# Expert stage of a two-layer decoder trunk: experts computed in interleaved pairs

**Trace summary.** One profiled execution on the slowest core, in us unless ns is written; L12 is line 12 of the kernel. 1 busy time (PEld: TensorE's weight loads), 2 busy tenths in 40 slices (PEclk: granted clock), 3 DMA queues, 4 the chain that ended last, 5 costly groups with the idle time before them and its releaser, 6 DMA issues.

```text
span 1274.4 us, 22674 instructions
## 1 busy us (share of the span) xinstructions
PE 1197.9 (94%) x8908; PEld 939.3 (74%) x8909; DVE 685.6 (54%) x1339; ACT 452.7 (36%) x611; POOL 570.7 (45%) x263
## 2 busy tenths in 40 slices
PE   4999999999999999999989999999999899999995
PEld 1999998999987555555558989999999665555552
DVE  2385888554137534443443769893448555343435
ACT  1644334446515111221253442534664131121211
POOL 0998967679930000000037979778899100000000
PEclk9999999999999999999989999999999899999998
DMA  9876675656759999999658557644564699989994
GB/s 372 321 270 247 245 283 200 246 217 260 262 194 425 426 423 427 428 428 429 241 203 351 195 212 286 240 154 176 192 241 170 237 423 418 426 330 427 428 428 177
DMA packets 30588, 384.22 MB, mean 301 GB/s; under 512 B 4592, under 2 KB 4976, under 8 KB 7088
## 3 DMA queue, kind: packets, MB, share of 16 engines
q1 hardware_dynamic: 28528, 371.88, 72.3%
q0 software_dynamic: 1984, 11.27, 2.3%
HBM read 382.09 MB, written 1.05 MB: 301 GB/s over the span
## 4 chain that ended last, share of the span: by engine, by line
PE 83%; DMA 7%; DVE 6%; ACT 2%; issue 1%; POOL 1%; SPq 0%; DVEq 0%; ACTq 0%
PE bank L1546 41%; PE bank L1758 17%; PE bank L1782 9%; PE bank L1543 7%; DMA ring<-in_w 4%; DMA ring<-in_w_in 3%; PE bank L1724 2%; PE bank L1519 2%; DVE bank L964 2%; PE bank L1710 1%; ACT shared L856 1%; PE bank L1770 1%; PE bank L1507 1%; PE bank L1664 1%; PE bank L1795 1%
## 5 line engine op out<-in xcount | busy, mean ns | idle before, releaser
L574 POOL TENSOR_TENSOR w_lo<-ring,w_hi 128x1024 fp32r<-128x1024 f32 x224 | 554.0, 2508 | 402.0 <-DVE shift_ln L1464 270.8
L721 ACT ACTIVATE w_hi<-ring 128x1024 fp32r<-128x1024 f32 x224 | 227.9, 1054 | 343.8 <-PE bank L1546 138.3
L1546 PE MATMUL bank<-u_hi,w_hi 128*128 128x256 f32 x1152 | 331.5, 288 | 8.3 <-DVE ya_lo L1105 3.0
L1546 PE MATMUL bank<-u_hi,w_lo 128*128 128x256 f32 x1152 | 327.8, 285 | 0.0
L1546 PE MATMUL bank<-u_lo,w_hi 128*128 128x256 f32 x1152 | 327.8, 285 | 0.0
L1758 PE MATMUL bank<-ring,shared 128*64 128x256 f32 x2112 | 234.8, 380 | 3.7 <-DMA ring<-in_w 3.7
L1546 PEld LDWEIGHTS bank<-u_hi,w_hi 128*128 128x128 f32 x1152 | 222.7, 193 | 18.1 <-issue 12.1
L1546 PEld LDWEIGHTS bank<-u_lo,w_hi 128*128 128x128 f32 x1152 | 222.8, 193 | 0.8 <-issue 0.8
L1546 PEld LDWEIGHTS bank<-u_hi,w_lo 128*128 128x128 f32 x1152 | 222.6, 193 | 0.0
L1758 PEld LDWEIGHTS bank<-ring,shared 128*64 128x64 f32 x2112 | 154.1, 137 | 92.6 <-issue 15.7
L964 DVE SCALAR_TENSOR_TENSOR bank<-shared,chan_sb,bank 128x256 f32<-128x256 f32 x464 | 183.7, 481 | 0.4
(11 more groups left out here) (235 smaller groups left out, 1485.3 us busy)
## 6 DMA issues: line engine op xcount, KB each, us to landing
ring<-in_w SPq DMA_DIRECT2D x92, 2048.0 KB, 14.6
ring<-in_w_in SPq DMA_DIRECT2D x27, 2048.0 KB, 9.5
ring<-in_w_ada SPq DMA_DIRECT2D x24, 2048.0 KB, 8.2
ring<-in_w_gate SPq DMA_DIRECT2D x12, 2048.0 KB, 8.5
ring<-in_w_branch SPq DMA_DIRECT2D x12, 2048.0 KB, 8.3
shared<-in_w SPq DMA_DIRECT2D x4, 2048.0 KB, 9.8
ring<-in_w_o SPq DMA_DIRECT2D x4, 2048.0 KB, 10.3
shared<-in_rows POOLq DMA_DIRECT2D x3, 1024.0 KB, 5.0
```

Of the source, the lines that this page charges most:

```text
L574: nc.gpsimd.tensor_tensor(w_lo[:, u % RAW, chunk(c), :], w_raw(u)[:, chunk(c), :], w_hi[:, m % 2, chunk(c), :], ALU.subtract).then_inc(w_l ...
L721: nc.scalar.activation(w_hi[:, m % 2, chunk(c), :], w_raw(u)[:, chunk(c), :], ACT.Copy).then_inc(w_hi_ready, 1)
L1546: ins = mm(banks[i][:, j * T:(j + 1) * T], w[:, k, at_m * P:(at_m + 1) * P], a[:, k, :], **flags)
```

**Starting point.**

| | before |
|---|---|
| median of 3 runs | 1276.41 us (1276.19 to 1281.42) |
| the profiled execution | 1276.34 us, span 1274.4 us |
| TensorE matmuls | 1197.9 us busy, 94% of the span |
| VectorE / ScalarE / GpSimd | 685.6 / 452.7 / 570.7 us busy |
| read from HBM | 382.09 MB, 301 GB/s over the span |
| mean granted TensorE clock | 0.982 |

**Task.**

```python
def expert_block(args):
    xb, e = args
    h = jax.nn.silu(xb @ w1[e]) * (xb @ w3[e])
    return h @ w2[e]
...
contrib = out_buf[dest] * gate_sorted.astype(u.dtype)[:, None]
out = jnp.zeros((n_tok, d), u.dtype).at[tok_sorted].add(contrib)
```

**Patch.** The two experts of a pair are interleaved on TensorE: both products of the first, the w1 product of the second, the turning of the first's hidden rows, the w3 product of the second, then the two third products with one combine and one turning of the picks between them. The tokens of the second expert get a buffer of their own (`xe_second`), and VectorE reads the block counts and row positions of the next pair into registers in the middle of a pair. Further blocks of the first expert of a pair run before the pair's common part, those of the second behind it. SyncE loads the matrices in the order of before, but into places that follow the order in which they are now released, with three arrangements that take turns; its loop over the pairs is written out. The diff, cut to its core:

```diff
@@ -135,8 +135,16 @@
...
-FIRST_PLACES = ((FIRST_KEPT, 0, 1), (2, 3, 4), (5, SEVENTH_KEPT, 0), (1, 2, 3))
-PLACES = ((4, 5, 0), (1, 2, 3))
+FIRST_PLACES = ((FIRST_KEPT, 2, 3), (0, 1, 4), (5, SEVENTH_KEPT, 2), (0, 1, 3))
+PLACES = (((4, 5, 0), (1, 2, 3)), ((4, 5, 1), (2, 0, 3)), ((4, 5, 2), (0, 1, 3)))
+FIRST_STREAM = ((2, 0, 1), (3, 0, 2), (0, 1, 0), (1, 1, 1), (4, 1, 2), (5, 2, 0))
+STREAM = ((0, 0), (0, 1), (0, 2), (1, 0), (1, 1), (1, 2))
+RELEASES = ((0, 0), (0, 1), (1, 0), (1, 1), (0, 2), (1, 2))
...
+def places_of(pair):
+    return FIRST_PLACES[2 * pair:2 * pair + 2] if pair < 2 else PLACES[(pair - 2) % len(PLACES)]
...
+        xe_second = sb("xe_second", [P, KD, BLOCK])
...
+        xes = (xe, xe_second[:])
...
@@ -497,14 +508,17 @@
...
+                def pair_done(pair):
+                    n = sp.value_load(blocks_i[0:1, bass.ds(2 * pair, 1)], min_val=1, max_val=T // BLOCK)
                     sp.reg_add(done, done, n)
-
-                def once_read(role):
-
-                    sp.wait_ge((h1_ready, h3_ready, y_ready)[role], sp.snap(done))
+                    sp.reg_mov(first_done, done)
+                    n = sp.value_load(blocks_i[0:1, bass.ds(2 * pair + 1, 1)], min_val=1, max_val=T // BLOCK)
+                    sp.reg_add(done, done, n)
+                def once_read(q, role):
+                    sp.wait_ge((h1_ready, h3_ready, y_ready)[role], sp.snap(done if q else first_done))
...
-                for n, s in zip(range(1, RING + 1), range(RING)):
+                for s, e, i in FIRST_STREAM:
                     mixer_left(s, None)
-                    matrix(n // 3, n % 3, s)
+                    matrix(e, i, s)
...
+                pair_done(0)
+                once_read(0, 1)
+                matrix(2, 2, 2)
+                once_read(1, 0)
+                matrix(3, 0, 0)
+                once_read(1, 1)
+                matrix(3, 1, 1)
...
+                for pair in range(3, MOE_PAIRS):
+                    pair_done(pair - 1)
+                    for read, (q, i) in zip(RELEASES, STREAM):
+                        once_read(*read)
+                        assert places_of(pair)[q][i] == places_of(pair - 1)[read[0]][read[1]]
+                        matrix(2 * pair + q, i, places_of(pair)[q][i])
...
@@ -844,26 +854,62 @@
...
+                def silu_of(b):
+                    act.wait_ge(hid_ready, b)
+                    act.wait_ge(h1_ready, b + 1)
+                    nc.scalar.activation(silu_e, ps_h1[:, 0:T], ACT.Silu).then_inc(silu_ready, 1)
+                def turned_of(b):
+                    act.wait_ge(turn_ready, b + 1)
+                    nc.scalar.activation(turned[:, 0:2 * P], ps_turn[:, 0:2 * P], ACT.Copy).then_inc(turned_ready, 1)
+                def rows_of(b, q, split_count):
+                    act.wait_ge(y_split, split_count)
+                    act.wait_ge(y_ready, b + 1)
+                    for h in range(2):
+                        nc.scalar.activation(y_two[q * BLOCK:(q + 1) * BLOCK, h * HALF:(h + 1) * HALF],
+                                             ps_y[h * BLOCK:(h + 1) * BLOCK, :], ACT.Copy).then_inc(y_copied, 1)
+                def turned_late(b, after, split_count):
+                    act.wait_ge(y_ready, b + 1)
+                    turned_of(after)
+                    rows_of(b, 0, split_count)
+                    rows_of(after, 1, split_count)
...
+                def two_experts(pair):
+                    further(pair, 0)
+                    b = act.snap(n_blk)
+                    after = act.snap(b + 1)
+                    split_count = act.snap(3 * act.snap(n_unit) - 2)
+                    silu_of(b)
+                    silu_of(after)
+                    turned_of(b)
+                    turned_late(b, after, split_count)
+                    act.reg_add(n_blk, n_blk, 2)
+                    act.reg_add(n_unit, n_unit, 1)
+                    further(pair, 1)
...
@@ -1386,62 +1439,108 @@
...
+                def tokens_of(b, first, q, i=0):
+                    dve.wait_ge(h3_ready, b)
+                    at_s = nc.s_assert_within(first + i * BLOCK, 0, SLOTS)
+                    v.tensor_copy(xes[q], sorted_ch[:, :, bass.ds(at_s, BLOCK)]).then_inc(xe_ready, 1)
...
+                def hidden_of(b):
+                    dve.wait_ge(turn_ready, b)
+                    dve.wait_ge(silu_ready, b + 1)
+                    dve.wait_ge(h3_ready, b + 1)
+                    v.tensor_tensor(hid, ps_h3[:, 0:T], silu_e, ALU.mult).then_inc(hid_ready, 1)
+                def gates_of(u):
+                    dve.wait_ge(pick_turned, u)
+                    v.tensor_reduce(slot_gate[:], ps_h1[:, T:2 * T], AX_X, ALU.add).then_inc(gates_summed, 1)
+                    v.tensor_scalar(picked[:], ps_h1[:, T:2 * T], 0.0, None, ALU.is_gt).then_inc(picked_ready, 1)
...
+                def two_experts(pair, where=None):
+                    n, first, second = dve.snap(next_n), dve.snap(next_first), dve.snap(next_second)
+                    further(pair, 0, n, first)
+                    b, u = dve.snap(n_blk), dve.snap(n_unit)
+                    after = dve.snap(b + 1)
+                    gated_count, hi_count = dve.snap(3 * u - 2), dve.snap(3 * u - 1)
+                    tokens_of(b, first, 0)
+                    if where == "first":
+                        after_drain(dve, l, ("gather", 1, KD // 2 - 1))
+                    tokens_of(b, second, 1)
+                    dve.wait_ge(pos_step, dve.snap(dve.snap(n_further) + (l + 1)))
+                    for q in range(2):
+                        ins = rows_picked(POS, 2 * pair + q, q)
+                    ins.then_inc(pick_ready, 1)
+                    split_y(b, u, gated_count, hi_count)
+                    alone(dve)
+                    n = blocks_of(2 * pair + 1)
+                    if where != "last":
+                        dve.reg_mov(next_n, blocks_of(2 * pair + 2))
+                        dve.reg_mov(next_first, start_of(2 * pair + 2))
+                        dve.reg_mov(next_second, start_of(2 * pair + 3))
+                    hidden_of(b)
+                    if where == "first":
+                        affine(0)
+                        affine(1)
+                    hidden_of(after)
+                    gates_of(u)
+                    dve.reg_add(n_blk, n_blk, 2)
+                    dve.reg_add(n_unit, n_unit, 1)
+                    further(pair, 1, n, second)
...
@@ -1735,68 +1836,119 @@
...
+                def turn_hidden(b):
+                    pe.wait_ge(hid_ready, b + 1)
+                    for c in range(2):
+                        ins = nc.tensor.transpose(ps_turn[:, c * P:(c + 1) * P], hid[:, c * P:(c + 1) * P], ident[:])
+                    ins.then_inc(turn_ready, 1)
+                def turn_picks(u):
+                    pe.wait_ge(pick_ready, u + 1)
+                    for t in range(TT):
+                        ins = nc.tensor.transpose(ps_h1[:, T + t * P:T + (t + 1) * P], pick[:, t], ident[:])
+                    ins.then_inc(pick_turned, 1)
...
+                def further(n, pair, q, places):
+                    with pe.If(n > 1):
+                        with pe.Fori(1, n):
+                            b, u = pe.snap(n_blk), pe.snap(n_unit)
+                            pe.wait_ge(xe_ready, b + 1)
+                            pe.wait_ge(picked_ready, u)
+                            first_product(pair, places, 0, q)
+                            first_product(pair, places, 1, q)
+                            pe.wait_ge(y_split, 3 * u)
                             combine()
-                        else:
-
-                            with pe.If(i > 0):
-                                combine()
-                        pe.wait_ge(hid_ready, b + 1)
-                        for c in range(2):
-                            ins = nc.tensor.transpose(ps_turn[:, c * P:(c + 1) * P], hid[:, c * P:(c + 1) * P], ident[:])
-                        ins.then_inc(turn_ready, 1)
-                        pe.wait_ge(pick_ready, b + 1)
-                        for t in range(TT):
-                            ins = nc.tensor.transpose(ps_h1[:, T + t * P:T + (t + 1) * P], pick[:, t], ident[:])
-                        ins.then_inc(pick_turned, 1)
-                        pe.wait_ge(turned_ready, b + 1)
-                        matrix_in(places[2])
-                        w = places_of[2]
-                        for f in range(KE):
-                            half, c = f // 2, f % 2
-                            for h in range(2):
-                                ins = mm(ps_y[h * BLOCK:(h + 1) * BLOCK, :],
-                                         turned[:, c * P + half * BLOCK:c * P + (half + 1) * BLOCK],
-                                         w[:, f, h * HALF:(h + 1) * HALF], start=(f == 0), stop=(f == KE - 1))
-                        ins.then_inc(y_ready, 1)
-                        pe.reg_add(n_blk, n_blk, 1)
-
```

(211 more changed lines are left out.)

52 lines of the change are left out of this document (11 added, 41 removed).

**After the run.** The kernel now needs 2.9% more time.

| | before | after |
|---|---|---|
| median | 1276.30 us (1274.59 to 1281.42, 4 runs) | 1314.47 us (1311.16 to 1317.38, 4 runs) |
| ratio after/before | | 1.0291 (95% interval 1.0252 to 1.0331) |
| span of the profiled execution | 1274.4 us | 1311.2 us |
| mean granted TensorE clock | 0.982 | 0.971 |

A forecast was written before the change was run, and what follows sets the result against it. TensorE and transfers were taken to run nearly level in the expert stage; TensorE's 21 us gain would go into transfer waits and a longer tail, summing to about zero, less 1 us: 1275.5 us, range 1268 to 1284.

The forecast's parts named there:

- 24.1 us of TensorE a pair in place of 25.4 us: Expert stage: filling TensorE's gaps and turning picks once saves 1.3 us a pair, 21 us over 16 pairs if only TensorE counted.
- what interleaving gains goes into waits for the transfers: First layer: load order stays, so TensorE's gain before 571 is waited away; 2.3 us lost, about as much won behind.
- The forecast sum of about zero: Both expert stages: gains and losses of the two layers together cancel to about zero; 1 us was taken off.
- the transfers of the second layer, 5.5 us idle before, end earlier, and that the longer work behind the last w3 (13.5 us) takes the gain: Second layer: earlier releases take about 4.5 us of idle; 13.5 us instead of 8.9 us behind the last w3 eats it.
- The strongest way to the other side, 1285 us by places freed too late: Around the long pair transfers stay idle; longer tail adds 4.6 us in both layers; slower by over 0.5% had 0.18.

**Why the prediction was wrong.**

The prediction said 1275.5 us with a range of 1268 to 1284; measured were 1314.47 us. The main cause of the loss is outside every term of its sum: TensorE waits for its own instructions. The change puts the bodies for further blocks, which only three experts of these inputs need, into TensorE's program at every pair, so that a pair holds four blocks' bodies in place of two, and it puts three such pairs into one loop. TensorE skips two bodies at nearly every pair and then mostly stands, 1.0 to 3.9 us at a time, and 11.40 and 10.67 us where the loop jumps back: 52.2 us in all, in 20 stands. With the loop written out and only the needed further bodies left in it, the same interleaved kernel took 1276.86 us.

- *24.1 us of TensorE a pair in place of 25.4 us.* Right as a figure for the work alone: 23.8 us where nothing held it up. Wrong as the time of a pair: this is the step that failed. It added up matmuls and transposes and took it for granted that the next instruction is always there, since the kernel before showed no gap between pairs. That kernel's loop was short enough to be kept (no instruction packet from 540 to 640 us, where the changed kernel has ten) and jumped over nothing long. With the gap and the slow clock behind it the pair from 464.43 to 493.75 took 29.3 us.
- *The clock.* No term either. In the two expert stages TensorE was busy for 440.3 us with the skips in and for 433.9 us without them, though it does the same. The 6.3 us are a net figure, as the kernel without skips has slow stretches too, behind its waits for matrices: four times 32 matmuls took 5.36 to 6.64 us in place of 3.60 us, 9.3 us together. So the stretches at the lower clock behind the gaps cost about 16 us, an estimate from these two.
- *The accounts.* The two expert stages are 34.0 us longer with the skips than without (492.7 against 458.7 us). Of this 6.3 us is the clock and 27.7 us TensorE standing longer: 52.2 us of gaps, less the 23.4 us for which it waited for matrices when there were no skips, make 28.8 us. The other 3.8 us between the spans of the two (1311.2 and 1273.4 us) lie outside the expert stages, where the two kernels do the same; runs of one kernel lie as far apart.
- *That what interleaving gains goes into waits for the transfers.* Right. Without the skips TensorE's waits for VectorE and ScalarE fell from 20.7 to 1.3 us, and its waits for matrices rose from 3.7 to 23.4 us. The experts of the first layer took 235.8 us against 235.0 us before, those of the second 222.9 us against 222.2 us (first expert product to the end of the last third product, by the chains). The forecast sum of about zero is what the kernel without skips shows, in part by luck, as the next point tells.
- *That the transfers of the second layer, 5.5 us idle before, end earlier, and that the longer work behind the last w3 (13.5 us) takes the gain.* Right in kind, with sizes off on both sides. Without the skips the transfers' share from 1130 to 1135 us is 1.01 where it was 0.26, and they end about 6 us earlier in the stage where 4.5 us were forecast (an estimate: at about 1244.8 us, 210 us into it, against 1253.3 us, 216 us into it, by the shares in windows of 5 us). The last matrix that TensorE waited for was the second expert's w1 and not its w3, and the work behind it took 20.3 us, from 1237.4 to 1257.6. In it is a term that the sum lacked: behind a wait of 3.05 us the granted clock was 0.54 over 6.65 us, and 32 matmuls took 6.64 us in place of 3.60 us.
- *The strongest way to the other side, 1285 us by places freed too late.* Not what happened: with the same places and releases and no skips there was no loss (1276.86 us).

That the length of what is skipped, and not interleaving, does it is shown from the other side too. The kernel before (1276.3 to 1278.6 us beside these runs), uninterleaved, with two never-taken bodies ahead of each pair from the third on, took 1338.75 us; with those bodies cut to a third product each, and as many jumps, 1279.63 us; with one jump over both full bodies, 1334.19 us. Three pairs in a loop that skips nothing took 1279.45 us and showed no gap at the jump back. With only its loop written out and the skips left in, the changed kernel took 1305.6 us, so some 9 of the 38 us are the jump back.

What stays open is the size of a single gap. For the same skip it ranges from 1.0 to 3.9 us in the changed kernel, the first pair boundary of the first layer, at 439.8 us, shows only 0.13 us, and in the second layer the stand is often split in two. Nor does the clock always fall behind one: after 3.79 us of standing at 629.77 us it stayed at 1.00, and 96 matmuls took 10.58 us. No run was made on either.

**What to carry to other kernels.**

When a change adds code that is mostly skipped, or makes a loop's body several times longer, count instructions on the engine that bounds the stage, and look for packets in the instruction queue during its loop: none means that the loop is kept, and this is a free ride that can be lost. Packets alone are no loss: code that runs straight on, with only the needed bodies in it, had six of them from 540 to 640 us and did not wait. Price a long skip on a busy TensorE by the gap and by the slow clock behind it, here up to 3.9 us and mostly 1.7 to 3.2 us more in the first layer (96 matmuls in 12.04 to 13.52 us in place of 10.36 us). It would follow that rare work belongs where the common path does not jump over it; no run here tried that for inputs that are not known beforehand. And where an engine and the transfers run level, removing the engine's waits moves them to the transfers (19.4 us gone, 19.7 us back) until the transfers start earlier or carry less.

**What the runs showed of the hardware that was not expected.**

- Skipping two blocks' bodies cost the uninterleaved kernel 1.6 to 4.8 us each time on TensorE, mostly over 4 us (48.1 us in 14 waits, of which two are short ones ahead of a layer's first expert), skipping two third products nothing measurable (ratio 1.0001, 0.9982 to 1.002). The Trainium skill, page "Runtime: NRT & Kernel Launch", section "Instruction fetch mechanics", says: "A taken branch whose target isn't in the current 2-page window forces a DMA fetch of the target page before execution can continue — an ifetch stall." The gaps agree with that in kind; no run here shows the window of two pages, and the next point speaks against it.
- A loop of six blocks' bodies, three times the one before, ran its second turn without one instruction packet (none in 540 to 640 us) and at the time of before (1.0008, 0.999 to 1.0026); one of twelve was fetched again, with 10.67 and 11.40 us at the jump back. A block shows about 90 matmuls and transposes in the chain and as many weight loads, so six bodies are an estimated 1080 instructions and twelve an estimated 2160. The same section of the Trainium skill states 128 KiB, or 2048 instructions, for TensorE. By that figure the first loop fits and the second does not, and the runs agree. The same section of the Trainium skill also remarks that only two lines of 16 KiB, 256 instructions each, are held. With that the runs do not agree: 1080 instructions are more than 512, and they ran their second turn without a fetch.
- An instruction packet carried 16 KB (97 packets, 1.59 MB). In the first layer's expert stage (from 400 us to 660 or 680 us) the loop of one pair took 6 packets, the loop of three pairs 9, and the changed kernel 27.
- Standing for 3.86 us was enough for the granted clock to be 0.60 over the next 3.71 us, and 3.05 us for 0.54 over the next 6.65 us; after another 3.79 us it stayed at 1.00.
